# A scan's decay clamp moved from VectorE to ScalarE, and an earlier load for a short convolution

## The diff under test

The clamp goes from VectorE to ScalarE as `relu(acum - dec)`, that is the negated value, in two halves of eight instructions at p = 13 and 14 (12 and 13 for the first group). The Exp takes the negative of it and is issued one unit later, at p = 15 (for the first group still at 14). The first load of `sc_in` is issued inside the last group, once TensorE has done the last matmuls that read `dec` and `cv` and the blocks that it reads are stored.

```diff
--- before.py
+++ after.py
@@ -572,6 +572,11 @@
             store_block(ev_v, "ez", b, 0, At(10 + b), b)
         all_stored(STORED["l2"] + 6)
 
+        def load_short(j):
+            for t in range(TH):
+                pool.dma_start(sc_in[:, t, :, :].rearrange("p a n -> p (a n)"),
+                               ev_v[:, t, 6144 + 2048 * j:6144 + 2048 * (j + 1)]).then_inc(c_in, 16)
+
         def sc_pair(i, last):
             g = At(1, i, 1)
             if not last:
@@ -583,6 +588,10 @@
                 load_ac(g)
                 pool.wait_ge(s_yg, g.times(1))
                 load_z(g)
+            if last:
+                pool.wait_ge(s_y, 4)
+                all_stored(STORED["sc"] + 2)
+                load_short(0)
             pool.wait_ge(s_gm, g.times(1))
             pool.tensor_tensor(g_r[:, :], g_ms[:, :], expo[:, :], ALU.pow).then_inc(s_gr, 1)
             store_block(ev_v, "sc", 1, i, At(13, i, 2), 1)
@@ -591,15 +600,9 @@
             sc_pair(i, False)
         sc_pair(3, True)
         all_stored(STORED["eout"])
-        for j in range(2):
-            if j:
-                pool.wait_ge(c_ut, 2 * j)
-                pool.wait_ge(c_wt, 2 * j)
-            else:
-                pool.wait_ge(turn_lo, 2 * TURN["x4"] + 2)
-            for t in range(TH):
-                pool.dma_start(sc_in[:, t, :, :].rearrange("p a n -> p (a n)"),
-                               ev_v[:, t, 6144 + 2048 * j:6144 + 2048 * (j + 1)]).then_inc(c_in, 16)
+        pool.wait_ge(c_ut, 2)
+        pool.wait_ge(c_wt, 2)
+        load_short(1)
         residual("eout", dx_v[2], halves(d_x4), lambda b: (sums_out, B0["eout"] + b + 3), 0)
 
         pool.memset(causal[:, :], 0.0).then_inc(mask_ready, 1)
@@ -1384,12 +1387,24 @@
                 act.wait_ge(dt_v, 5)
                 nc.scalar.activation(d_end[:, :], d_end[:, :], ACT.Exp).then_inc(act_once, 1)
                 nc.scalar.activation(e_ac[:, :], acum[:, 32:64], ACT.Exp).then_inc(act_once, 1)
+            if p in (12, 13):
+                decays(At(0), p - 12)
             if p == 14:
                 open_decays(At(0))
 
+        def decays(n, t):
+
+            if t == 0:
+                act.wait_ge(s_ac, n.times(16, 16))
+            for h in range(HG):
+                d_ = dec[:, t, h * P:(h + 1) * P]
+                last = nc.scalar.activation(d_, d_, ACT.Relu, scale=-1.0,
+                                            bias=acum[:, bass.ds(n.times(HG, 32 * t + h), 1)])
+            last.then_inc(s_min, 1)
+
         def open_decays(n):
-            act.wait_ge(s_min, n.times(1, 1))
-            nc.scalar.activation(dec[:, :, :], dec[:, :, :], ACT.Exp).then_inc(s_dec, 1)
+            act.wait_ge(s_min, n.times(2, 2))
+            nc.scalar.activation(dec[:, :, :], dec[:, :, :], ACT.Exp, scale=-1.0).then_inc(s_dec, 1)
 
         for b in range(2):
             splits("ez", 8, 8 * b, 0, 0, lambda k: time_steps(8 * b + k))
@@ -1428,7 +1443,9 @@
                     last = nc.scalar.activation(zth[:, t, :], yb[:, t, :], ACT.Square,
                                                 accum_out=g_ss[:, t:t + 1])
                 last.then_inc(s_sq, 1)
-            if p == 14 and not last_group:
+            if p in (13, 14) and not last_group:
+                decays(n + 1, p - 13)
+            if p == 15 and not last_group:
                 open_decays(n + 1)
 
         def sc_pair(i, last_group):
@@ -1915,19 +1932,6 @@
                 dve.wait_ge(pe_once, 5)
                 nc.vector.tensor_copy(ac_t[:, :], ps_s[0:64, 0:P]).then_inc(dt_v, 1)
                 dve.wait_ge(act_once, 9)
-            if p == 14:
-                decays(At(0))
-
-        def decays(n):
-
-
-            dve.wait_ge(s_ac, n.times(16, 16))
-            for t in range(TH):
-                for h in range(HG):
-                    d_ = dec[:, t, h * P:(h + 1) * P]
-                    last = nc.vector.tensor_scalar(d_, d_, acum[:, bass.ds(n.times(HG, 32 * t + h), 1)],
-                                                   0.0, ALU.subtract, ALU.min)
-            last.then_inc(s_min, 1)
 
         splits("ez", 16, 0, 0, 0, time_steps)
         dve.wait_ge(mask_ready, 2)
@@ -2014,8 +2018,6 @@
                 dve.wait_ge(s_sq, n.times(1, 1))
                 nc.vector.tensor_scalar(g_ms[:, :], g_ss[:, :], 1.0 / NBW, EPS, ALU.mult, ALU.add)\
                     .then_inc(s_gm, 1)
-                if not last_group:
-                    decays(n + 1)
             if p == 14:
                 dve.wait_ge(s_gr, n.times(1, 1))
                 for t in range(TH):
```

## What the kernel has to compute

```python
def ssd_chunked(xs, dt, a, bm, cm):
    ...
    a_cum = jnp.cumsum((dt * a).reshape(b_, nc, SSD_CHUNK, SSD_GROUPS, hpg), axis=2)
    seg = a_cum[:, :, :, None] - a_cum[:, :, None, :]
    causal = (jnp.arange(SSD_CHUNK)[:, None] >= jnp.arange(SSD_CHUNK)[None, :])[:, :, None, None]
    decay = jnp.exp(jnp.where(causal, seg, -jnp.inf))
    cb = jnp.einsum('bcqgn,bckgn->bcqkg', cm, bm)
    y_diag = jnp.einsum('bcqkg,bcqkgh,bckghp->bcqghp', cb, decay, xdt)
    ...

def even_layer(...):
    ...
    sc_b, sc_c, sc_v, sc_z, ssd_z, ssd_xbc, ssd_dt, mq, mz = _split(proj, EVEN_SPLITS)
    y_a = sc_b * causal_depthwise_conv(sc_c * sc_v, sc_conv_w)
    y_a = y_a * jax.nn.silu(sc_z)
    ...
    return x + jnp.concatenate([y_a, y_b, y_m], axis=-1) @ w_out
```

## Baseline

| | us |
|---|---|
| median of 3 runs | 2797.73 |
| lowest, highest | 2793.82, 2798.75 |
| span of the profiled execution | 2795.7 |
| TensorE busy (matmul) | 2732.3 (98%) |
| VectorE busy | 1530.1 (55%) |
| ScalarE busy | 1348.7 (48%) |
| GpSimd busy | 196.8 (7%) |
| HBM traffic over the span | 209 GB/s |

### Profiler output for the unedited kernel

One profiled execution on the slowest core, in us unless ns is written; L12 is line 12 of the kernel. 1 busy time (PEld: TensorE's weight loads), 2 busy tenths in 40 slices (PEclk: granted clock), 3 DMA queues, 4 the chain that ended last, 5 costly groups with the idle time before them and its releaser, 6 DMA issues. The chain is left out here.

```text
span 2795.7 us, 37117 instructions
## 1 busy us (share of the span) xinstructions
PE 2732.3 (98%) x12582; PEld 2263.8 (81%) x12582; DVE 1530.1 (55%) x1864; ACT 1348.7 (48%) x1777; POOL 196.8 (7%) x282
## 2 busy tenths in 40 slices
PE   7999999999999999999999999999998999999997
PEld 5888888888888888888888878888777889887786
DVE  4544455556555555554454654436776655556654
ACT  5544455654444444444444544435554445554443
POOL 2000011100000000000000011000000000121100
PEclk9999999999999999999999999989999999999999
DMA  7666666666665555555656766647556756684464
GB/s 257 220 218 220 217 223 211 200 233 217 221 200 188 188 189 183 197 188 204 218 201 214 238 205 216 212 160 242 201 189 206 245 203 211 239 275 162 158 211 158
DMA packets 160091, 582.73 MB, mean 208 GB/s; under 512 B 18806, under 2 KB 18867, under 8 KB 159233
## 3 DMA queue, kind: packets, MB, share of 16 engines
q1 hardware_dynamic: 132768, 483.45, 51.5%
q0 software_dynamic: 27232, 98.05, 10.5%
HBM read 539.44 MB, written 43.56 MB: 209 GB/s over the span
## 5 line engine op out<-in xcount | busy, mean ns | idle before, releaser
L1578 DVE TENSOR_TENSOR w_lo<-raw,w_hi 128x1024 fp32r<-128x1024 f32 x922 | 1123.8, 1224 | 972.3 <-ACT w_hi L1145 965.4
L1145 ACT ACTIVATE w_hi<-raw 128x1024 fp32r<-128x1024 f32 x922 | 968.4, 1059 | 944.9 <-PE acc L680 907.9
L678 PE MATMUL acc<-w_hi,x_t_hi 128*128 128x512 f32 (+1 forms) x2400 | 955.6, 398 | 1.0 <-DVE w_lo L1578 0.8
L680 PE MATMUL acc<-w_hi,x_t_lo 128*128 128x512 f32 (+1 forms) x2400 | 936.3, 390 | 0.0
L679 PE MATMUL acc<-w_lo,x_t_hi 128*128 128x512 f32 (+1 forms) x2400 | 935.5, 390 | 0.0
L678 PEld LDWEIGHTS acc<-w_hi,x_t_hi 128*128 128x128 f32 x2400 | 453.2, 189 | 95.9 <-issue 5.2
L680 PEld LDWEIGHTS acc<-w_hi,x_t_lo 128*128 128x128 f32 x2400 | 452.5, 189 | 93.9
L679 PEld LDWEIGHTS acc<-w_lo,x_t_hi 128*128 128x128 f32 x2400 | 453.4, 189 | 90.2 <-issue 1.9
L678 PE MATMUL acc<-w_hi,ff_t_hi 128*128 128x512 f32 x352 | 137.3, 390 | 0.0
L680 PE MATMUL acc<-w_hi,ff_t_lo 128*128 128x512 f32 x352 | 137.0, 389 | 0.0
L679 PE MATMUL acc<-w_lo,ff_t_hi 128*128 128x512 f32 x352 | 136.9, 389 | 0.0
(11 more groups left out here) (378 smaller groups left out, 2639.4 us busy)
## 6 DMA issues: line engine op xcount, KB each, us to landing
raw<-stream SPq DMA_DIRECT2D x922, 512.0 KB, 4.0
d_in<-tile POOLq DMA_DIRECT2D x20, 512.0 KB, 3.5
d_ev<-tile POOLq DMA_DIRECT2D x20, 512.0 KB, 3.7
d_x<-tile POOLq DMA_DIRECT2D x16, 512.0 KB, 3.9
xin<-d_x POOLq DMA_DIRECT2D x16, 512.0 KB, 7.3
qkv<-d_in POOLq DMA_DIRECT2D x32, 192.0 KB, 3.6
xin<-x POOLq DMA_DIRECT2D x8, 512.0 KB, 6.5
gates<-d_in POOLq DMA_DIRECT2D x8, 512.0 KB, 5.6
```

Of the source, the lines that this page charges most:

```text
L678: nc.tensor.matmul(out, a_hi, w_hi[:, s, w], start=first and c == 0, stop=False)
L680: mm = nc.tensor.matmul(out, a_lo, w_hi[:, s, w], start=False, stop=last and c == UCH - 1)
L1145: nc.scalar.activation(w_hi[:, u.slot, :], raw[:, u.slot, :], ACT.Copy).then_inc(hi_ready, 1)
L1578: nc.vector.tensor_tensor(w_lo[:, s, :], raw[:, s, :], w_hi[:, s, :].bitcast(F32), ALU.subtract).then_inc(lo_ready, 1)
```

## A guess before measuring

TensorE, busy for 98% of the span, was taken to bound the kernel. Early load 9.5 us less 2.7 us for the clamps gave 6.8 us, 12 at the high end; 8 was taken: 2789.7 us, range 2782 to 2796.

## Measured

The kernel needs nearly the same time, 0.2% less.

The changed kernel takes 2791.53 us (median of 20 runs, 2788.24 to 2794.29), the kernel before 2797.03 us beside it (20 runs, 2793.82 to 2798.75). The ratio is 0.998, 95% interval 0.9973 to 0.9986: faster by 5.5 us, 0.2%. The profiled execution has a span of 2792.3 us, 3.4 us under that of before, so its trace shows less gain than the medians do.

A forecast was written before the change was run, and what follows sets the result against it.

The forecast's parts named there:

- The early load: Before the short convolution's first transposes: load can start about 20 us sooner, removing 7.7 us stall and 1.8 us low clock; 9.5 us.
- The forecast margin of 0.7 us: Before the convolution's transposes: VectorE's and ScalarE's steps fit in after the earlier load with perhaps 0.7 us to spare.
- The low clock: After a stall of TensorE: granted clock 0.57 over the next 4 us, costing 1.8 us more (4 us times 0.43).
- The clamps, forecast as a stall that moves back by one unit: Ends of three scan groups: stall moves to the next group's transposes; 2.7 us lost, or 2.6 us gained if clock stays up.
- a Relu was taken at 0.2 us apiece: ScalarE at group end: sixteen Relus of about 0.2 us fill 3.4 us, so it reaches the copies at 1964, as before.
- The clock, forecast to fall after the moved stall: After each group's moved stall: 0.9 us gained, then 1.8 us of low clock paid, 0.9 us lost; otherwise clock stays up.
- The sum: Whole kernel: 9.5 - 2.7 = 6.8 us gain at the low end, 12 at the high end, 8 taken.
- The way to a slower kernel: Relus of 0.4 us: 9 us more stall in three groups, some 6 us late weights outweigh 9.5; 2803 us, slower 0.04.

## Looking back

### Why the prediction was right in its range, and which term was mis-sized

**Main cause.** The kernel got 5.5 us faster because the short convolution's first operands are loaded 1.4 us after the start of the last group's closing products (2127.85 against 2126.46) and no longer 21.8 us after it (2142.67 against 2120.89), which took away the one stall of 7.7 us in which TensorE waited for them, and its low clock after (0.57 over 4 us). With the load moved alone the kernel took 2787.93 us against 2796.66 us (ratio 0.9971, interval 0.9959 to 0.9982). The clamps on ScalarE, as the change places them, brought nothing and by the traces took a part back: moved alone they gave 2797.88 against 2796.66 us (ratio 1.0008, interval 0.9998 to 1.0017).

**The early load, forecast at 9.5 us (7.7 us of stall and 1.8 us of low clock): right.** The traces show 9.10 us less from the last group's products to the convolution (42.81 to 33.71 us), the runs 8.7 us by the medians. The forecast margin of 0.7 us for VectorE's and ScalarE's steps ahead of the first half's transposes was 0.5 us: VectorE's last step ends at 2158.40 (2157.17 + 1.23), TensorE comes at 2158.87 and does not wait. A wait of 0.5 us stands before the second half's, whose operands come by the second load. The low clock was priced at 1.8 us as 4 us times 0.43; that product is 1.7.

**The clamps, forecast as a stall that moves back by one unit instead of going: right in kind, wrong in where the two ends come to lie.** The forecast had the turn of the gated output 2 us sooner and the next group's transposes 0.9 us sooner. Counted from the end of the first group's products, the turn came 1.05 us sooner (13.80 us instead of 14.85) and the transposes 0.43 us later (20.55 instead of 20.12). With the clamps on ScalarE, TensorE waits 7.0 us before the turn of the gated output, where it was 8.9 us, and 8.7 us at the next group's transposes, where it was nothing. In the first group ScalarE has no idle time from 1956 to 1967, and the copies of the turned tile wait in its queue though their input has been there for 2.7 us (1963.1 to 1965.78). The Trainium skill says the same of the queue ("PSUM — Partial Sum Buffer", section "Engine vs sequencer instructions"): the queues of ScalarE and VectorE are strictly first in, first out. The trace agrees: the copies start only when the Exp and the weight tile issued before them have gone by, at 1965.78. Two runs show that it is this queue: with the Exp alone put behind the copies the second wait fell from 8.7 to 2.6 us and the time to 2785.14 us; with clamps and Exp moved to the middle of the group the first wait fell to 0.4 us in each group and the second vanished, though a new one of 2.3 to 2.4 us came in behind them in each group (2790.59 us).

**The term that was mis-sized: a Relu was taken at 0.2 us apiece.** In the changed kernel it takes 0.387 us, and eight of them 2.43 us, so one every 0.29 us. Sixteen take 4.9 us, not the forecast's 3.4 us, which would have filled ScalarE's old wait for VectorE (3.55 us) without delaying anything. So ScalarE came to the copies at 1965.78 and not at 1964; 0.6 us of these 1.6 us is that the whole trace runs later there (the marks of the first group stand at 1948.22 and 1947.61). And VectorE waited 1.98 us for the weight tile that stands between the Relus, of which eight Relus of 0.2 us would have taken off about 0.7 us (8 times 0.09); that stretches the first wait, to 1.8 us. The Trainium skill has a formula for this case ("ScalarE: Activation LUTs", section "What ACT_TABLE_LOAD costs"): 280 ns and 0.833 ns per column for an instruction whose bias is one value per partition, with 93 ns of overlap between neighbours. At 128 columns that is 387 ns each and one every 294 ns as an estimate. The trace agrees: 387 ns for one, and 2.43 us for eight is one every 292 ns. The estimate in the forecast was scaled from instructions of 256 and 2048 columns, one of them without such a bias, and came out a third too low.

**The clock, forecast to fall after the moved stall (0.9 us lost per group) or else to stay up (0.9 us gained): both happen.** After stalls of 2.9 us the granted clock fell in the first two groups of the profiled execution of the changed kernel (0.65 and 0.71 over 4 us), not in the third (1.00); with the clamps moved alone it fell in all three of the one profiled. Why it stays up after one and not after another is open.

**The clamps' cost in sum.** The profiled scan got 4.96 us longer, more than the 2.7 us forecast. About 1.2 us of that is the third group, where the first Relu waited 1.14 us for the DMA that loads the decays, a wait that the forecast did not have. The runs put the clamps' whole cost at 1.2 us (moved alone) and at 3.6 us (2791.53 for the full change against 2787.93 with the load alone). The 20 runs of the changed kernel spread over 6 us (2788.24 to 2794.29), which falls of 1.7 us each, more in one execution than in another, would fit. The recorded mean clocks do not settle it: the three lowest (0.991) belong to three of the eight longest runs, but three others of those eight stand at 0.993, as most of the short ones do.

**The sum.** Forecast 8 us less (6.8 at the low end, 12 at the high end), 2789.7 us; measured 5.5 us less, 2791.53 us. That lies within the stated 2782 to 2796, but the gain is smaller than the low end of the sum: the load's term came nearly as forecast (9.1 or 8.7 for 9.5), and the clamps took back more, by the Relus' size and the third group's wait. The profiled execution was also helped by luck: its clock fell in two groups and not in three, worth 1.7 us. The way to a slower kernel, Relus of 0.4 us and late weight tiles, did not come: the instructions do last 0.39 us, but they overlap, and TensorE's matmuls waited for weight tiles only 0.2 us in all from 1895 to 2190 us.

### What to carry to other kernels

Before moving work from a busy engine to one with idle time, ask what stands behind it in the new engine's queue and who waits for that: here ScalarE was 48% busy and its idle time was of no use while the work stood ahead of copies that TensorE needed. With the Exp behind those copies the same move gave 2785.14 us, under the 2787.93 us with the clamps left on VectorE. Count many small instructions by their start-to-start time on the engine that will run them, in the same form (0.29 us on ScalarE against 0.20 us on VectorE at 128 columns). Look for transfers that wait for more than their own buffers: here one earlier issue removed a wait of 7.7 us and was worth more than the whole change (8.7 against 5.5 us).

### What the runs showed of the hardware

- A Relu of 128x128 with a bias per partition takes 0.387 us on ScalarE and one starts every 0.29 us; VectorE's clamp of the same size took 0.278 us and one started every 0.20 us.
- A stall of TensorE of 1.8 us left the granted clock at 1.00 over the 4 us after its end in all six cases (two each in the changed kernel, with the clamps alone and with the Exp behind the copies). Of six stalls of 2.9 us before the same transposes (three in the changed kernel, three with the clamps alone) five were followed by a stretch of 4 us at 0.57 to 0.71 and one by 1.00, and one of 3.03 us before the turn by 1.00 as well. Shorter ones were followed by a fall too: all six of 2.83 or 2.84 us before the turn (0.59 to 0.64; three in the kernel before, three with the load alone), and three of four of 2.3 to 2.4 us in the middle of a group (0.58). Of two before the turn, one of 2.43 us was followed by 0.68 and one of 2.49 us by 1.00. The same stall in the same code can cost 2.9 us or 4.6.
